# Hybrid attention and retention layer on eight cores: attention masks moved from TensorE to GpSimd, group norm centred through Wv, retention scores issued one step earlier

### What is the reference?

```python
h = rmsnorm(x, norm_g)
proj = h @ w_in                                  # 1024 -> 2816
aq, ak, av, az, rq, rk, rv, rz = split(proj)     # 512,128,128,512,256,256,512,512
# attention: 8 heads of 64, 2 key/value heads, blocks of 128 queries against the
# previous and the current block of 128 keys; query i sees key j of the previous
# block if j > i, of the current block if j <= i, and none before position 0
s = where(valid, (q @ k.T) * 64**-0.5, -1e30)
p = softmax(concat([s, sink]))[..., :-1]
a = (p @ v) * silu(az)
# retention: 4 heads, q and k of 64 (rotated by position), v of 128, chunks of 128
sc = (q @ k.T) * decay_in                        # lower triangle of gamma**(i-j)
o = sc @ v + (q * q_dec) @ state
state = state * gamma**128 + (k * k_dec).T @ v
o = (o - mean(o)) * rsqrt(var(o) + 1e-6)         # per head, over its 128 columns
r = o * ret_gn_g * silu(rz)
out = rmsnorm(x + concat([a, r]) @ w_out, final_g)
```

### Which lines change?

The mask matmuls go, but for the first block of the first chunk; instead GpSimd selects on the exponentials in place, two instructions of 128x1024 a chunk. SC works on pairs of banks with one exponential for each pair. scT of a chunk is issued one step earlier, between P and P2. The columns of Wv are centred per head when they are loaded, so the group norm needs no mean: a square on ScalarE, a sum on VectorE and two multiplications take the place of the copy, the bn_stats and bn_aggr and the multiplications of before. Its gain goes into the rows of Wo. The attention gate is multiplied by the reciprocal denominator before it meets PSUM. Of the retention operands, q is now kept in two zero-padded copies and k in one, and the state has one copy of 128 rows in place of two zero-padded ones; the heads are reordered to match. Bank 7 joins pool A. The list of loads loses two mask tables and a table of gains. In the diff, what a stage loses stands above in the kernel, and "..." marks what is left out.

```diff
-    pools={"A": [0, 1, 2], "B": [3, 4, 5, 6]},
-    order=[("load", -9, -4), ("tload", -4, -4), ("GF", 2, None), ("M", None, 2), ("scT", None, 1), ("PV", None, 1),
+    pools={"A": [0, 1, 2, 7], "B": [3, 4, 5, 6]},
+    order=[("load", -9, -4), ("tload", -4, -4), ("GF", 2, None), ("M", None, 2), ("PV", None, 1),
            ("OR", None, 1), ("KV", None, 1), ("O", None, 2), ("G", 1, None), ("R", None, 0), ("SC", None, 0),
-           ("T", -2, -2), ("P", -1, -1), ("P2", -1, -1), ("GT", 1, None), ("front", -4, -3)],
+           ("T", -2, -2), ("P", -1, -1), ("scT", None, 0), ("P2", -1, -1), ("GT", 1, None), ("front", -4, -3)],
...
+    vmean = sb("vmean", [128, 4], F32)
+    gn_col = sb("gn_col_s", [128, 8], F32)
-    qT, b_qT = slots("qT", 2, [128, 2, 128], BF16)
-    kTp = [[sb(f"kTp{i}_{r}", [128, 2, 128], BF16) for r in range(2)] for i in range(2)]
-    b_kTp = [Buf(f"kTp{i}") for i in range(2)]
+    kT, b_kT = slots("kT", 2, [128, 2, 128], BF16)
+    qTp = [[sb(f"qTp{i}_{r}", [128, 2, 128], BF16) for r in range(2)] for i in range(2)]
+    b_qTp = [Buf(f"qTp{i}") for i in range(2)]
...
-    PT = [[sb(f"PT{i}_{u}", [128, 512], BF16) for u in range(4)] for i in range(2)]
-    b_PT = [[Buf(f"PT{i}_{u}") for u in range(4)] for i in range(2)]
+    PT = [[sb(f"PT{i}_{u}", [128, 1024], BF16) for u in range(2)] for i in range(2)]
+    b_PT = [[Buf(f"PT{i}_{u}") for u in range(2)] for i in range(2)]
...
+    def alloc_pair(pool):
+        lst = pools[pool]
+        rr[pool] += rr[pool] % 2
+        i = lst[rr[pool] % len(lst)]
+        rr[pool] += 2
+        return ps_all[:, i * 512:(i + 2) * 512], [b_bank[i], b_bank[i + 1]]
...
+        if scaled == "v":
+            v = st_t[:, 0:512].rearrange("p (h e) -> p h e", h=4)
+            S.add("dve", lambda e: e.tensor_reduce(out=vmean[:], in_=v, axis=AX.X, op=ALU.add),
+                  reads=[b_st], writes=[b_vmean])
+            S.add("dve", lambda e: e.tensor_scalar(out=vmean[:], in0=vmean[:], scalar1=g_col[:, kb:kb + 1],
+                                                   scalar2=1.0 / 128, op0=ALU.mult, op1=ALU.mult),
+                  reads=[b_vmean, b_const], writes=[b_vmean])
+            S.add("dve", lambda e: e.scalar_tensor_tensor(
+                out=dst[:, kb, 0:512].rearrange("p (h e) -> p h e", h=4), in0=v, scalar=g_col[:, kb:kb + 1],
+                in1=vmean[:].unsqueeze(2).to_broadcast([128, 4, 128]), op0=ALU.mult, op1=ALU.subtract),
+                reads=[b_st, b_vmean, b_const], writes=[b_dst[kb]])
...
+        if scaled == "o":
+            col = gn_col[:, kb:kb + 1] if kb >= 4 else None
...
     def norm_q(c, g):
         if g != 0:
             return
...
+        small, bb = alloc("A")
         S.add("pe", lambda e: e.matmul(small[:, 0:512], lhsT=ones_bf[:], rhs=sqq[0][:], start=True, stop=True),
...
+              reads=[b_sqq[0], b_misc], writes=[bb])
         S.add("dve", lambda e: e.tensor_reduce(out=Mq[c % 2][:, 0:1], in_=small[:, 0:512], axis=AX.X, op=ALU.max),
...
+              reads=[bb], writes=[b_Mq[c % 2]])
...
+        S.add(cp(kT[s2][:].rearrange("p a b -> p (a b)"), pb[:, 256:512]), reads=[bb], writes=[b_kT[s2]])
         for r in range(2):
...
+            S.add(cp(qTp[s2][r][r * 64:(r + 1) * 64, :, :].rearrange("p a b -> p (a b)"),
+                     pb[r * 64:(r + 1) * 64, 0:256]),
+                  reads=[bb], writes=[b_qTp[s2]])
...
+        for blk in range(2):
+            bank, bb = alloc_pair("B")
+            sk = sk_prev if blk == 0 else sk_cur
+            first = m == 0 and blk == 0
+            for g in range(2):
+                if first:
+                    S.add("pe", lambda e, bank=bank, g=g: e.matmul(bank[:, g * 512:(g + 1) * 512], lhsT=ident_bf[:],
+                                                                   rhs=masks[:], start=True, stop=False),
+                          reads=[b_const, b_constB], writes=[bb[g]])
+                S.add("pe", lambda e, bank=bank, sk=sk, g=g, first=first: e.matmul(
+                    bank[:, g * 512:(g + 1) * 512], lhsT=kTa[sk][g][:], rhs=aqT[s2][:], start=(not first), stop=True),
+                    reads=[b_kTa[sk], b_aqT[s2]], writes=[bb[g]])
+            S.add("act", lambda e, blk=blk, bank=bank: e.activation(out=PT[s2][blk][:], in_=bank, func=AF.Exp,
+                                                                    bias=negC[s2][:, 0:1], scale=ATT_SCALE),
+                  reads=bb + [b_negC[s2]], writes=[b_PT[s2][blk]])
+            if first:
+                continue
+            sgn, op = (1, ALU.is_gt) if blk == 0 else (-1, ALU.is_ge)
+            S.add("pool", lambda e, blk=blk, sgn=sgn, op=op: e.affine_select(
+                out=PT[s2][blk][:], in_=PT[s2][blk][:], pattern=[[0, 8], [-sgn, 128]], compare_op=op, fill=0.0, base=0,
+                channel_multiplier=sgn), reads=[b_PT[s2][blk]], writes=[b_PT[s2][blk]], cost={"pool": 1.3})
...
     def st_scT(c):
         s2 = c % 2
         bank, bb = alloc("B")
...
+        for j in range(2):
+            for r in range(2):
+                q = r * 2 + j
+                S.add("pe", lambda e, j=j, r=r, q=q: e.matmul(
+                    bank[:, q * 128:(q + 1) * 128], lhsT=kT[s2][:, j, :], rhs=qTp[s2][r][:, j, :], start=True, stop=True),
+                    reads=[b_kT[s2], b_qTp[s2]], writes=[bb])
+        S.add("dve", lambda e: e.tensor_tensor(out=scD[s2][:], in0=bank, in1=causal[:], op=ALU.mult),
               reads=[bb, b_constB], writes=[b_scD[s2]])
...
     def st_PV(c):
+        pair, bb = alloc_pair("B")
...
+        v = pair.rearrange("p (g x) -> p g x", g=2)[:, :, 0:260].rearrange("p g (j d) -> p g j d", j=4)
+        dn = den[s2][:].rearrange("p (t g j) -> p t g j", t=2, g=2)
+        S.add("dve", lambda e: e.tensor_tensor(out=dn[:, 0], in0=v[:, :, :, 64],
+                                               in1=esk[s2][:].rearrange("p (g j) -> p g j", g=2), op=ALU.add),
+              reads=bb + [b_esk[s2]], writes=[b_den[s2]])
         S.add("dve", lambda e: e.reciprocal(out=den[s2][:, 8:16], in_=den[s2][:, 0:8]),
               reads=[b_den[s2]], writes=[b_den[s2]])
...
+        ga = gate[s2][:, 0:512].rearrange("p (h d) -> p h d", h=8)
+        S.add(tt(ga, ga, den[s2][:, 8:16].unsqueeze(2).to_broadcast([128, 8, 64]), ALU.mult),
+              reads=[b_den[s2], b_gate[s2]], writes=[b_gate[s2]])
+        S.add("dve", lambda e: e.tensor_tensor(
+            out=mix[s2][:, 0:512].rearrange("p (g j d) -> p g j d", g=2, j=4), in0=v[:, :, :, 0:64],
+            in1=gate[s2][:, 0:512].rearrange("p (g j d) -> p g j d", g=2, j=4), op=ALU.mult),
+            reads=bb + [b_gate[s2]], writes=[b_mix[s2]])
...
     def st_KV(c):
+        rvv = rv[c % 3][:].rearrange("p (r j e) -> p j r e", r=2, j=2)
         for j in range(2):
             S.add("pe", lambda e, j=j: e.matmul(bank[:, j * 256:(j + 1) * 256],
...
+                                                lhsT=qk[c % 4][:, 256 + j * 128:256 + (j + 1) * 128], rhs=rvv[:, j],
+                                                start=True, stop=True),
...
+        S.add(cp(Sbf[sn][:], Sst[:], ("act", "dve", "pool")), reads=[b_S], writes=[b_Sbf[sn]])
...
     def st_OR(c):
...
+        S.add("act", lambda e: e.activation(out=osq[0][:], in_=bank, func=AF.Square), reads=[bb], writes=[b_osq[0]])
+        S.add("dve", lambda e: e.tensor_reduce(out=G[:, 0:4], in_=osq[0][:].rearrange("p (h e) -> p h e", h=4),
+                                               axis=AX.X, op=ALU.add), reads=[b_osq[0]], writes=[b_gns[s2]])
+        S.add("dve", lambda e: e.tensor_scalar(out=G[:, 4:8], in0=G[:, 0:4], scalar1=1.0 / 128, scalar2=GN_EPS,
+                                               op0=ALU.mult, op1=ALU.add),
               reads=[b_gns[s2]], writes=[b_gns[s2]])
...
+        S.add("pool", lambda e: e.tensor_tensor(out=G[:, 8:12], in0=G[:, 4:8], in1=neghalf[:, 0:4], op=ALU.pow),
               reads=[b_gns[s2], b_misc], writes=[b_gns[s2]])
...
+        S.add("dve", lambda e: e.tensor_tensor(out=gg[0][:], in0=bank, in1=gate[s2][:, 512:1024], op=ALU.mult),
+              reads=[bb, b_gate[s2]], writes=[b_gg[0]])
+        S.add(tt(mix[s2][:, 512:1024].rearrange("p (h e) -> p h e", h=4), gg[0][:].rearrange("p (h e) -> p h e", h=4),
+                 G[:, 8:12].unsqueeze(2).to_broadcast([128, 4, 128]), ALU.mult),
+              reads=[b_gg[0], b_gns[s2]], writes=[b_mix[s2]])
...
-    dk = gam[None, :] ** (-(i[:, None] + 1.0)) / 8.0
+    dk = gam[None, :] ** (127.0 - i[:, None]) / 8.0
+    causal = np.concatenate([np.where(j <= i, 1.0 / cd[2 * jj + r], 0.0) for r in range(2) for jj in range(2)],
+                            1).astype(np.float32)
```

More of the change, by code:

```diff
@@ L419, in build_program @@
     b_S = Buf("S")
-    Sbfp = [[sb(f"Sbfp{i}_{r}", [128, 2, 128], BF16) for r in range(2)] for i in range(2)]
-    b_Sbfp = [Buf(f"Sbfp{i}") for i in range(2)]
+    Sbf, b_Sbf = slots("Sbfp", 2, [128, 2, 128], BF16)
     den, b_den = slots("den", 2, [128, 16], F32)
```

(130 more changed lines are left out.)

52 lines of the change are left out of this document (15 added, 37 removed).

### What did one profiled run look like?

The page is one execution under the profiler, slowest core; times in us unless marked ns, Lnnn a source line. Parts: engine busy times, 40 slices in busy tenths (PEclk is TensorE's granted clock), DMA queues, the critical chain, the costliest instruction groups (busy, mean ns, idle before and its releaser), DMA issues.

```text
span 791.5 us, 18335 instructions; the slowest of 8 cores (778.9 to 791.5 us)
## 1 busy us (share of the span) xinstructions
PE 673.7 (85%) x5681; PEld 415.1 (52%) x5681; DVE 561.7 (71%) x1522; ACT 531.2 (67%) x973; POOL 132.3 (17%) x188
## 2 busy tenths in 40 slices
PE   1375677688999999999999999999999999999963
PEld 0143444454555555666555566555566555556531
DVE  1165356524687887887888888887887888888873
ACT  4275657466567777777786777767777777777641
POOL 3136335400011111111110111111111111011011
PEclk9989888969999999999999999999999999999986
DMA  5999898821020331320412214220422222110002
GB/s 127 315 303 301 249 264 267 268 81 54 2 68 1 103 100 39 97 68 1 141 61 68 76 61 134 68 67 3 134 68 67 69 80 81 42 54 29 1 27 80
DMA packets 30191, 81.51 MB, mean 103 GB/s; under 512 B 3728, under 2 KB 9104, under 8 KB 30096
## 3 DMA queue, kind: packets, MB, share of 16 engines
q1 hardware_dynamic: 30096, 80.34, 32.6%
HBM read 63.55 MB, written 16.78 MB: 101 GB/s over the span
## 4 chain that ended last, share of the span: by engine, by line
PE 74%; DMA 9%; DVE 5%; issue 5%; SPq 2%; ACT 2%; POOL 1%; DVEq 0%; POOLq 0%; ACTq 0%
PE ps L606 31%; PE ps L946 14%; PE ps L612 9%; DMA wstage<-w_b 5%; PE ps L770 3%; PE ps L773 3%; DMA wstage<-w_a 3%; PE ps L599 2%; SPq L459 2%; DMA xs<-x_all 2%; PE ps L935 2%; PE ps L898 1%; DVE scD L796 1%; PE ps L809 1%; PE ps L856 1%
## 5 line engine op out<-in xcount | busy, mean ns | idle before, releaser
L606 PE MATMUL ps<-Wa,hT 128*128 128x512 bf16 (+2 forms) x1032 | 171.1, 321 | 6.3 <-ACT Wa L550 3.6
L606 PEld LDWEIGHTS ps<-Wa,hT 128*128 128x128 bf16 x1032 | 90.8, 101 | 64.3 <-issue 6.7
L946 PE MATMUL ps<-Wo,mixT 128*128 128x512 bf16 x512 | 119.0, 387 | 1.6 <-ACT mixT L472 1.3
L606 PE MATMUL ps<-Wb,hT 128*128 128x512 bf16 x512 | 115.7, 379 | 0.0
L776 ACT ACTIVATE PT<-ps,negC 128x512 bf16<-128x512 f32 x128 | 86.1, 687 | 3.5 <-PE ps L599 2.4
L606 PEld LDWEIGHTS ps<-Wb,hT 128*128 128x128 bf16 x512 | 50.1, 98 | 60.4
L946 PEld LDWEIGHTS ps<-Wo,mixT 128*128 128x128 bf16 x512 | 50.7, 100 | 58.6 <-issue 6.9
L582 ACT ACTIVATE junk<-xs 128x1024 bf16<-128x1024 f32 x64 | 67.1, 1048 | 19.5 <-DMA xs<-x_all 17.2
L588 POOL TENSOR_TENSOR stat<-stat,neghalf 128x1 f32<-128x1 f32 x64 | 36.3, 581 | 228.6 <-DVE stat L585 198.0
L917 POOL TENSOR_TENSOR gns<-gns,neghalf 128x4 f32<-128x4 f32 x32 | 35.5, 1108 | 223.6 <-DVE gns L913 175.3
L612 PE MATMUL ps<-hT,Wb 128*128 128x128 bf16 x1024 | 63.8, 221 | 0.0
(11 more groups left out here) (114 smaller groups left out, 1239.4 us busy)
## 6 DMA issues: line engine op xcount, KB each, us to landing
xs<-x_all SPq DMA_DIRECT2D x64, 512.0 KB, 6.2
out<-yy SPq DMA_DIRECT2D x32, 512.0 KB, 3.6
tb<-tabs SPq DMA_DIRECT2D x32, 256.0 KB, 5.6
wstage<-w_b SPq DMA_DIRECT2D x16, 384.0 KB, 8.4
tb<-tabs_pre SPq DMA_DIRECT2D x32, 128.0 KB, 7.5
wstage<-w_a SPq DMA_DIRECT2D x8, 512.0 KB, 10.2
wstage<-w_o SPq DMA_DIRECT2D x8, 512.0 KB, 6.2
wstage<-w_a SPq DMA_DIRECT2D x8, 128.0 KB, 3.1
```

Source lines behind the costliest of these rows:

```text
L606: S.add("pe", lambda e, kb=kb: e.matmul(bank[:, c0:c0 + n], lhsT=hT[c % 2][:, kb * 128:(kb + 1) * 128], rhs=W[:, kb, w0:w0 + n], start=(kb ...
L946: S.add("pe", lambda e, kb=kb, bank=bank, half=half: e.matmul(bank[:, 0:512], lhsT=mixT[s2][:, kb * 128:(kb + 1) * 128], rhs=Wo[:, kb, hal ...
```

### How long did it take before?

| | before |
|---|---|
| time, median of 3 runs | 794.61 us (792.88 to 795.18) |
| the profiled execution: its own time | 793.44 us |
| its slowest core (core 1), the profile's span | 791.5 us |
| spans of the eight cores | 778.9 to 791.5 us |
| TensorE busy, by matmuls | 673.7 us (85%) |
| VectorE busy | 561.7 us (71%) |
| ScalarE busy | 531.2 us (67%) |
| GpSimd busy | 132.3 us (17%) |

### What happened to the run time?

Faster: a run takes 2.9% less time than it did.

The changed kernel takes 771.28 us (median of 4 runs, 766.87 to 773.02), against 794.08 us for the kernel before on the same chip: a ratio of 0.9705, with a 95% interval of 0.966 to 0.9749. That is about 23 us less. The forecast was 749 us, about 45 us less; half of it came. Two executions, one of the kernel before and one of the last experiment, ran in a slower state, in which the four cores of one die show a granted clock of 0.82 to 0.84 and the time is some 95 us longer; no time given here includes them.

The account below looks back on a forecast made before the run. The prediction took TensorE's matmul chain to set the pace in the main chunks, with one regular wait a step at OR. Sum: 27 + 14 + 5 - 1 = 45 us less, giving 749 us, range 738 to 764.

Parts of the forecast that it names:

- The masks, 27 us: In TensorE's chain, 126 of the 128 mask matmuls go, at 0.22 us each, so about 27 us less.
- GpSimd off the path: Two selections take about 4 us at 1.89 us each, while TensorE has about 11 us of other matmuls before PV.
- feared 7 us: Strongest way to slower: selections of about 7 us delay PV, net loss about 2.5 us in each of 32 steps, about 870 us.
- The wait at OR, 14 us: With scT ahead of P2, the wait at OR's first matmul for masked retention scores should close; 14 us counted.
- The end, 4 us: At the end, a shorter group norm returns about 5 of 11.1 us exposed; selections before the last PV take perhaps 1 back.

Follow-up runs that it names:

- the last experiment: Changed kernel with M issued between scT's new place and P2, and scT put back ahead of PV: 776.7 us, ratio 0.9803 to the kernel before.

### Why the forecast had the direction and the price of the masks, and was wrong by half

The main cause of the measured 23 us is the mask matmuls that left TensorE's path, about 27 us. The rest of the change gave 17 us at the retention output OR and 11 us at the end, and took as much back: O, the output projection, now waits for ScalarE's copy of the transposed mix, 0.73 us a step, 20 us over the 31 steps, T, the transposes of the next chunk's x, waits 0.29 us a step, 7 us, and smaller waits came to 3 us. That leaves 25 us; the start, which varies between cores by more than that, was 3.6 us longer.

**The masks, 27 us: right.** The forecast took 126 matmuls at 0.22 us from the chain. With the masks put back on TensorE and all else changed, the kernel took 798.1 us against 771.3 us, 26.8 us more, with waits elsewhere that grew and shrank by about as much. The price was read from the spacing of matmuls in the chain, 0.22 us, and not from their mean duration in the list of groups, 379 ns, which overlaps from one matmul to the next.

**GpSimd off the path: right.** A selection of 128x1024 took 1.12 us, where the forecast allowed 1.89 us and feared 7 us. PV waited for one once, 0.2 us, in the whole span.

**The wait at OR, 14 us: the step that failed.** The forecast let the wait of OR's first matmul for the masked retention scores close, by issuing those scores one step earlier. It did close, from 0.57 to 0 us a step, 17 us in all, more than the 14 us counted. The forecast booked that as time, and did not ask what else the wait and the four matmuls of scT were doing. They stood between M, which transposes mix, and O, which needs the transposes copied by ScalarE, 1.02 us. Before, O started 0.14 to 1.8 us after that copy had ended, mostly 0.6 to 0.9 us. With scT and the wait gone, PV, OR and KV are what is left to hide the copy, and they are too short: in a common step O waits 0.26 us. In about one step of four ScalarE, which works in its given order, has a scaling and a tanh ahead of the copy, and O waits 1.7 to 2 us. Those seven steps hold 13 of the 20 us. There the lost cover, 0.57 us of wait and 0.22 us of matmuls, is less than half of each wait; the rest goes with the order that the build-time scheduler gave ScalarE in this kernel. No run changed that order alone, so how the 20 us divide between the two is not shown. The Trainium skill, "TensorE: Matmul & The Clock Gate", section "Architectural detail: the array is 16× 32×32, not 1× 128×128", calls ScalarE's and VectorE's queues strict FIFO; the trace agrees, with the copy starting only at 417.49 us behind a scaling that had itself waited 1.77 us.

That O waits for the copy, and not for VectorE, which the view of waits names, was shown by moving M alone: issued before the two gate projections, with O on the same banks as before, the kernel took 753.7 us, and O's wait fell to at most 0.07 us a step. A part of these 17.6 us, about 0.2 us a step, is T's wait, which went away in the scheduler's new order; M got nearly as much.

The two moves belong together. scT early and M late, as the change has it, took 771.3 us; scT late and M late 765.8 us; both early 753.7 us; scT late and M early 776.7 us. Moving scT forward cost about 5 us, little more than the noise, or gave 23 us, depending on where M is; the scheduler's new order is part of each of these numbers. In the last case a third cover was missing: M waits 0.47 us a step for the bank that ScalarE's square of k reads last.

**The end, 4 us: too small.** The forecast took half of the two waits for mix, 11.1 us, as the gain of a shorter group norm. The stretch from the last scores on shrank by 11.7 us; 0.9 us of it is that step's masks, so 11 us answer to the 4 us of the forecast. Both waits are gone, 11.1 us, but the first of them was replaced by a wait of 2.7 us for the copy of q. In the second place mix was ready while the matmuls of O before it still ran. With the waits went time at the low clock, which the forecast did not have: TensorE's own work in this stretch fell from 17.0 to 12.4 us, 3.7 us more than the masks explain, and the last O alone from 6.3 us at a granted clock of 0.50 to 3.6 us at 1.00. No run changed the group norm alone, so its share in this is argued from the trace.

The account over the 31 steps: the masks 26.3 us and the wait at OR 17.4 us less, the waits at O 19.6 us, at T 7.2 us and before the gate projections and the scores 3.0 us more, in sum 13.9 us less; the trace shows 14.5 us.

What stays open: why T's wait comes and goes. It goes with where the scheduler puts the scaling of x on ScalarE, and that place differs in every kernel here; no run changed it alone.

### What carries over to other kernels?

A wait on the engine that sets the pace is also cover: before it is counted as saved, list what other engines finish during it, and what the next matmuls need of that. Work that is moved forward takes its cover away from what it used to stand in front of, so move the next eviction's producer with it. Where a scheduler orders the other engines anew at each build, read their new order before a wait is put down to the edit alone. Price matmuls by their spacing in the chain, and when the view of waits names a result that the waiting stage does not read, look for the copy that ended just before. At the end of a kernel, a wait of TensorE can cost more than its length, when the matmuls behind it run at the lower clock.

### What did the runs show of the hardware that was not expected?

For the first half of the rotated q and k, VectorE subtracts two products, both float32 operands in SBUF. Two of its instances in the changed kernel, without and with a selection running on GpSimd when it starts:

```profile
410.85 0.42 DVE L485 TENSOR_TENSOR qk<-rotu,rotw 128x256 bf16<-128x256 f32 x1
```

```profile
447.69 1.09 POOL L797 TENSOR_SCALAR_AFFINE_SELECT PT<-PT 128x1024 bf16<-128x1024 bf16 x1 [3.64 <-ACT PT L791]
447.97 1.09 DVE L485 TENSOR_TENSOR qk<-rotu,rotw 128x256 bf16<-128x256 f32 x1
```

It took 0.42 us alone and 1.09 us when a selection was under way, ending 0.28 us after it; of eleven instances from 400 to 600 us, five took 1.09 to 1.15 us, each ending 0.28 us after a selection. With the masks back on TensorE, and no selection, the mean of eleven was 425 ns. In these rows it mattered which of the two began first: the product that writes the second half of mix, also with two operands in SBUF, took 0.69 us in each of 15 instances in which a selection began while it ran, from 300 to 700 us, and 1.61 us near the end of the kernel, where it began 0.02 us after a selection:

```profile
745.81 1.61 DVE L485 TENSOR_TENSOR mix<-gg,gns 128x512 bf16<-128x512 f32 x1 [0.50 <-POOL gns L921]
```

In the main chunks VectorE had room, and no wait of TensorE there is put down to it. The Trainium skill, "GPSIMD Engine Reference", section "1. Specifications", says that GpSimd's SBUF interfaces are shared with VectorE and contended by instructions with two SBUF inputs; these rows agree, and add that a VectorE instruction which began during a selection ended a fixed 0.28 us after it in all five instances, as if held until then.
